# FFN up projections: the high weights times high and low activations in one product of 512 columns

**Trace summary.** How to read it: one execution, slowest core, us unless ns; L and a number is a source line. 1 busy time by engine, 2 the same in 40 slices (tenths; PEclk the granted TensorE clock), 3 DMA queues, 4 the chain that set the end, 5 groups by cost and what they waited for, 6 DMA issues and landing times.

```text
span 1782.6 us, 35585 instructions
## 1 busy us (share of the span) xinstructions
PE 1763.1 (99%) x14304; PEld 1719.1 (96%) x14304; DVE 1249.8 (70%) x1811; ACT 1001.0 (56%) x1494; POOL 82.2 (5%) x138
## 2 busy tenths in 40 slices
PE   8999999999999999999999999999999999999998
PEld 7999999999999998999999999999999999999997
DVE  7667868766787886787876687798555776565555
ACT  5676555655655566655566755566443655355343
POOL 2000000011000013000000000003000020000000
PEclk9999999999999999999999999999999999999999
DMA  9445655543565545565554456556555544436552
GB/s 298 151 143 159 198 187 161 182 139 122 166 203 182 168 168 166 166 202 182 167 191 139 147 175 204 181 176 199 187 181 178 167 165 140 167 111 204 180 179 93
DMA packets 238423, 306.34 MB, mean 172 GB/s; under 512 B 13698, under 2 KB 212916, under 8 KB 238268
## 3 DMA queue, kind: packets, MB, share of 16 engines
q1 hardware_dynamic: 236692, 300.27, 51.9%
q0 software_dynamic: 1504, 4.28, 0.7%
q10 hardware_dynamic: 104, 0.07, 0.0%
HBM read 303.53 MB, written 1.07 MB: 171 GB/s over the span
## 4 chain that ended last, share of the span: by engine, by line
PE 94%; ACT 3%; DVE 2%; issue 1%; DMA 0%; DVEq 0%; ACTq 0%
PE ps L1002 29%; PE ps L1003 29%; PE ps L1004 29%; PE ps L1167 1%; ACT sb_w_hi L831 1%; DVE sb_w_lo L1544 1%; PE ps L1187 0%; PE ps L1254 0%; PE ps L1217 0%; PE ps L1204 0%; PE ps L1159 0%; PE ps L1015 0%; PE ps L1281 0%; DMA sb_work<-in_x 0%; PE ps L1242 0%
## 5 line engine op out<-in xcount | busy, mean ns | idle before, releaser
L1002 PE MATMUL ps<-sb_a_hi,sb_w_hi 128*128 128x256 f32 x3120 | 894.0, 287 | 6.9 <-ACT sb_a_hi L878 3.1
L1003 PE MATMUL ps<-sb_a_lo,sb_w_hi 128*128 128x256 f32 x3120 | 884.3, 283 | 0.0
L1004 PE MATMUL ps<-sb_a_hi,sb_w_lo 128*128 128x256 f32 x3120 | 884.1, 283 | 0.0
L1544 DVE TENSOR_TENSOR sb_w_lo<-sb_raw,sb_w_hi 128x2048 fp32r<-128x2048 f32 x283 | 646.8, 2291 | 328.8 <-ACT sb_w_hi L831 328.5
L831 ACT ACTIVATE sb_w_hi<-sb_raw 128x2048 fp32r<-128x2048 f32 x283 | 538.3, 1906 | 242.8 <-PE ps L1004 233.9
L1002 PEld LDWEIGHTS ps<-sb_a_hi,sb_w_hi 128*128 128x128 f32 x3120 | 599.7, 192 | 16.5 <-issue 10.1
L1003 PEld LDWEIGHTS ps<-sb_a_lo,sb_w_hi 128*128 128x128 f32 x3120 | 599.9, 192 | 0.8
L1004 PEld LDWEIGHTS ps<-sb_a_hi,sb_w_lo 128*128 128x128 f32 x3120 | 599.8, 192 | 0.0
L1002 PE MATMUL ps<-sb_hh,sb_w_hi 128*128 128x256 f32 x912 | 257.1, 282 | 0.0
L1003 PE MATMUL ps<-sb_hl,sb_w_hi 128*128 128x256 f32 x912 | 256.8, 282 | 0.0
L1004 PE MATMUL ps<-sb_hh,sb_w_lo 128*128 128x256 f32 x912 | 256.6, 281 | 0.0
(11 more groups left out here) (232 smaller groups left out, 1435.1 us busy)
## 6 DMA issues: line engine op xcount, KB each, us to landing
sb_raw<-in_ffn_w_up SPq DMA_DIRECT2D x102, 1024.0 KB, 5.4
sb_raw<-in_ffn_w_down SPq DMA_DIRECT2D x66, 1024.0 KB, 4.9
sb_raw<-in_da_w_qkv SPq DMA_DIRECT2D x24, 1024.0 KB, 6.4
sb_raw<-in_ffn_w_gate SPq DMA_DIRECT2D x22, 1024.0 KB, 5.3
sb_raw<-in_w_o SPq DMA_DIRECT2D x16, 1024.0 KB, 4.9
sb_raw<-in_sb_w_qkv SPq DMA_DIRECT2D x12, 1024.0 KB, 5.2
sb_raw<-in_xa_wkv SPq DMA_DIRECT2D x8, 1024.0 KB, 5.3
sb_raw<-in_w_in SPq DMA_DIRECT2D x8, 1024.0 KB, 5.6
```

The costliest lines, as they stand in the source:

```text
L1002: pe.matmul(o, hi1, hi2, start=start, stop=False, skip_group_check=True)
L1003: pe.matmul(o, hi1, lo2, start=False, stop=False, skip_group_check=True)
L1004: return pe.matmul(o, lo1, hi2, start=False, stop=stop, skip_group_check=True)
L1544: dve.tensor_tensor(w_lo[:, a % RING, :], raw[:, a % RING, :], w_hi[:, a % RING, :].bitcast(F32), ALU.subtract).then_inc(lo_ready, 1)
```

**Starting point.**

| | before |
|---|---|
| time, median of 3 | 1784.57 us |
| profiled execution, own time | 1784.35 us |
| span of its trace | 1782.6 us |
| TensorE matmul busy | 1763.1 us (99%), 14304 instructions |
| VectorE busy | 1249.8 us (70%) |
| ScalarE busy | 1001.0 us (56%) |
| DMA queue q1 | 300.27 MB, 51.9% of 16 engines |
| chain that ended last | PE 94%, ACT 3%, DVE 2%, issue 1% |
| mean granted TensorE clock | 0.997 |

**Task.**

```python
SEQ, D_MODEL, D_FF, D_FF_2, CONV_W = 256, 1024, 2752, 2816, 3

def conv_gated_ffn(h, w_up, conv_w, conv_b, w_down):      # 4 times
    u = h @ w_up                                          # 256 x 1024 @ 1024 x 5504
    C = u.shape[-1]
    u = lax.conv_general_dilated(u, conv_w[:, None, :].astype(u.dtype), window_strides=(1,),
                                 padding=[(CONV_W - 1, 0)], dimension_numbers=('NWC', 'WIO', 'NWC'),
                                 feature_group_count=C) + conv_b
    gate, val = jnp.split(u, 2, axis=-1)
    return (jax.nn.silu(gate) * val) @ w_down

def swiglu(h, w_gate, w_up, w_down):                      # twice
    return (jax.nn.silu(h @ w_gate) * (h @ w_up)) @ w_down

x = x + conv_gated_ffn(rmsnorm(x, ffn_norm[layer]), ...)
```

**Modification.** In the steps 2 to 9 of each FFN the first two products become one: the same high weights against a tile that holds high and low activations side by side, 512 columns into one whole bank. The third product, low weights by high activations, adds 256 columns to the second half of that bank. Gate and value of a chunk now take a bank each, so a step uses all four banks. The two halves of a bank have to be added: ScalarE copies the second half (of gate and value together, 128 x 512) to SBUF, VectorE adds it to the first half in PSUM, and a second VectorE instruction multiplies by 1/rms. Bank release follows the addition; TensorE waits for the chunk of the step before in place of the chunk two steps before.

```diff
--- before.py
+++ after.py
@@ -72,7 +72,7 @@
 
 def plan():
 
-    c = dict(n=0, u=0, f=0, stat=0, sqs=0, scaled=0, tree=0, x=4, hd=0, sg=0, rg=0, tk=0, mix=0, fill=[0, 0])
+    c = dict(n=0, u=0, f=0, stat=0, sqs=0, scaled=0, tree=0, x=4, hd=0, sg=0, rg=0, tk=0, us=0, mix=0, fill=[0, 0])
     out = []
 
     def stat(ph):
@@ -122,7 +122,7 @@
 
     def ffn(F, wup, wdown, conv, dst, stat):
         ph = dict(kind="ffn", bias_used=c["sg"], index=c["hd"] // NSTEP, F=F, act=0, fill=c["fill"][0] - 1, n=c["n"],
-                  u=c["u"], f=c["f"], hd=c["hd"], up=wup, down=wdown, conv=conv, dst=dst, stat=stat, x=c["x"])
+                  u=c["u"], f=c["f"], hd=c["hd"], up=wup, down=wdown, conv=conv, dst=dst, stat=stat, x=c["x"], wide=True, us=c["us"])
         if conv == DEPTH - 1:
 
             ph["mem"] = dict(gain=G_MEM, act=1, fill=c["fill"][1])
@@ -132,6 +132,7 @@
         c["u"] += NCH
         c["f"] += NCH
         c["hd"] += NSTEP
+        c["us"] += 2 * (NSTEP - 3) if ph["wide"] else 0
         c["x"] += 4 if dst == "x" else 0
 
     def qkv(w, nq, nk, nv, k="k"):
@@ -199,8 +200,8 @@
         w_hi = sb("w_hi", [P, RING, BE], F32R)
         w_lo = sb("w_lo", [P, RING, BE], F32R)
         x = sb("x", [P, KC, T])
-        a_hi = [sb(f"a_hi{i}", [P, KC, T], F32R) for i in range(2)]
-        a_lo = [sb(f"a_lo{i}", [P, KC, T], F32R) for i in range(2)]
+        a_hl = [sb(f"a_hl{i}", [P, 2, KC, T], F32R) for i in range(2)]
+        a_hi, a_lo = [t[:, 0, :, :] for t in a_hl], [t[:, 1, :, :] for t in a_hl]
         qT = sb("qT", [P, KC, T])
         kT = sb("kT", [P, KC, T])
         v = sb("v", [P, QB, D])
@@ -228,6 +229,7 @@
         eps_t = sb("eps_t", [P, 2])
 
 
+        u_low = work[:, 3072:4096].rearrange("p (c h t) -> p c h t", c=2, h=2)
         us = work[:, 0:1024].rearrange("p (c h t) -> p c h t", c=2, h=2)
         acc = work[:, 1024:2048].rearrange("p (c h t) -> p c h t", c=2, h=2)
         sil = work[:, 2048:2560].rearrange("p (c t) -> p c t", c=2)
@@ -298,6 +300,8 @@
         half_done = sem("half_done")
         bank_done = sem("bank_done")
         u_free = sem("u_free")
+        us_ready = sem("us_ready")
+        low_copied = sem("low_copied")
         x_ready = sem("x_ready")
         act_hi = [sem(f"act_hi{i}") for i in range(2)]
         act_lo = [sem(f"act_lo{i}") for i in range(2)]
@@ -428,6 +432,19 @@
 
             return s0 == NSTEP - 1 and ph["F"] == F1
 
+        def wide(ph, s0):
+
+            return ph["wide"] and 2 <= s0 < NSTEP - 1
+
+        def wide_parts(ph, c, e):
+
+            low = wide_bank(ph, 0, c)
+            return PS[:, low:low + 2, e * T:(e + 1) * T]
+
+        def wide_bank(ph, part, c):
+
+            return 4 + (ph["u"] + 2 * c + part) % 4
+
         def rows(ph, s0, c):
 
             return slice(HD, P) if packed(ph, s0) and c else slice(0, P)
@@ -945,7 +962,10 @@
                                 return
                             u = ph["u"] + 2 * s0 + c
                             f = ph["f"] + 2 * s0 + c
-                            act.wait_ge(u_free, u + 1 + 2 * s)
+                            if wide(ph, s0):
+                                act.wait_ge(us_ready, ph["us"] + 2 * (s0 - 2) + c + 1 + 2 * s)
+                            else:
+                                act.wait_ge(u_free, u + 1 + 2 * s)
                             if f >= 2:
                                 act.wait_ge(hid_ready, f - 1 + 2 * s)
                             ps = rows(ph, s0, c)
@@ -956,8 +976,21 @@
                                                scale=cw[ps, bass.ds(at + rw + 64 * s, 1)],
                                                bias=cw[ps, bass.ds(at + rb + 64 * s, 1)]).then_inc(conv_acc, 1)
 
+                        def copy_low(c):
+
+                            if not wide(ph, s0):
+                                return
+                            if c == 0:
+                                act.wait_ge(half_done, ph["hd"] + s0 + 1 + s)
+                            else:
+                                act.wait_ge(blocks_done, b + 2 + 3 * s)
+                            act.wait_ge(u_free, ph["u"] + 2 * s0 + c - 1 + 2 * s)
+                            act.activation(u_low[:, c, :, :], wide_parts(ph, c, 1), ACT.Copy).then_inc(low_copied, 1)
+
+                        copy_low(0)
                         newest_tap(0)
                         split(b + (3 if packed(ph, s0) else 4), s)
+                        copy_low(1)
                         newest_tap(1)
                         for c in range(2):
                             f, ps = ph["f"] + 2 * s0 + c, rows(ph, s0, c)
@@ -965,7 +998,10 @@
                                 act.wait_ge(conv_t0, 2 * f + 1 + 4 * s)
                                 src = acc[ps, c, 0, :]
                             else:
-                                act.wait_ge(u_free, ph["u"] + 2 * s0 + c + 1 + 2 * s)
+                                if wide(ph, s0):
+                                    act.wait_ge(us_ready, ph["us"] + 2 * (s0 - 2) + c + 1 + 2 * s)
+                                else:
+                                    act.wait_ge(u_free, ph["u"] + 2 * s0 + c + 1 + 2 * s)
                                 act.wait_ge(hid_ready, f - 1 + 2 * s)
                                 src = us[ps, c, 0, :]
                             act.activation(sil[ps, c, :], src, ACT.Silu).then_inc(sil_ready, 1)
@@ -1344,6 +1380,12 @@
                 def up_product(s0, part, c, k):
                     u, wl, cs = ph["u"] + 2 * s0 + c, weights(up_block(ph, s0, part), KC), slice(c * P, (c + 1) * P)
 
+                    if wide(ph, s0):
+                        o = PS[:, wide_bank(ph, part, c), :]
+                        pe.matmul(o.rearrange("p (e t) -> p e t", e=2), wl[0][:, k, cs], a_hl[a][:, :, k, :], start=k == 0,
+                                  stop=False, skip_group_check=True)
+                        return pe.matmul(o[:, T:2 * T], wl[1][:, k, cs], a_hi[a][:, k, :], start=False, stop=k == KC - 1,
+                                         skip_group_check=True)
                     return product(UB[u % 4][:, part * T:(part + 1) * T], wl[0][:, k, cs], wl[1][:, k, cs],
                                    a_hi[a][:, k, :], a_lo[a][:, k, :], k == 0 and part == 0, k == KC - 1)
 
@@ -1375,7 +1417,11 @@
                             first = s0 == 0 and part == 0
                             c, k = (i % 2, i // 2) if first else (i // KC, i % KC)
                             u = ph["u"] + 2 * s0 + c
-                            if part == 0 and k == 0 and u >= 4:
+                            if wide(ph, s0) and s0 == 2 and k == 0:
+                                pe.wait_ge(u_free, u - 3 + max(part, c) + part * c)
+                            elif wide(ph, s0 - 1) and part == 0 and k == 0:
+                                pe.wait_ge(u_free, u - 1 + 2 * s)
+                            elif part == 0 and k == 0 and u >= 4:
                                 pe.wait_ge(u_free, u - 3 + 2 * s)
                             if first and c == 0:
                                 wait_slice(k)
@@ -1391,7 +1437,7 @@
                     for part in range(2):
                         b, u = up_block(ph, s0, part), ph["u"] + 2 * s0 + part
                         wait_block(pe, b)
-                        pe.wait_ge(u_free, u - 3)
+                        pe.wait_ge(u_free, u - (1 if ph["wide"] else 3))
                         wh, wl = weights(b, KC)
                         for h in range(2 - part):
                             cs = slice(h * P, (h + 1) * P)
@@ -1907,6 +1953,14 @@
                                                         ALU.mult)
                             ins.then_inc(u_free, 1)
                             return
+                        if wide(ph, s0):
+                            dve.wait_ge(low_copied, ph["us"] + 2 * (s0 - 2) + c + 1 + 2 * s)
+                            dve.tensor_tensor(us[:, c, :, :], wide_parts(ph, c, 0), u_low[:, c, :, :], ALU.add)\
+                                .then_inc(u_free, 1)
+                            dve.wait_ge(u_free, u + 1 + 2 * s)
+                            dve.tensor_tensor(us[:, c, :, :], us[:, c, :, :], both(r_all[:, 0, :]), ALU.mult)\
+                                .then_inc(us_ready, 1)
+                            return
                         dve.tensor_tensor(us[:, c, :, :], pairs(UB[u % 4]), both(r_all[:, 0, :]), ALU.mult).then_inc(u_free, 1)
 
                     def older_taps(c):
```

**Effect.** The kernel now needs 2.0% more time.

The changed kernel takes 1819.74 us, the median of 4 runs (1818.95 to 1820.34), beside 1784.61 us of the kernel before on the same chip: a ratio of 1.0195, 95% interval 1.0183 to 1.0207. It is 35 us slower. The span of the profiled execution went from 1782.6 to 1818.2 us.

The account below looks back on a forecast made before the run. TensorE bounded the FFN steps; after the change the VectorE and ScalarE chain, 18.5 us against 17.0, would limit convolution FFNs: 22 us longer for four, plain FFNs keeping their 3 us saving, giving 1803 us, range 1782 to 1822.

Parts of the forecast that it names:

- VectorE and ScalarE would become the limit in the convolution FFNs: In four convolution FFNs: their chain takes 18.5 us a step, above TensorE's 17.0, making the four 22 us longer.
- the plain ones would gain: The two plain FFNs, which have no taps, keep their saving of 3 us.
- the chain grows by 1.3 us for two more VectorE instructions: Each of two takes gets a second VectorE instruction of about 0.65 us, 1.3 us added to the chain.
- 1.05 us for the wait on the copy: The second take waits for ScalarE's low copy, made only after its split, and starts about 1.05 us later.
- the chain's own period was 16.2 us: Before the change, VectorE and ScalarE needed 16.2 us between two takes of a second chunk, 1 us under TensorE's period.
- 4.6 us of slack carry the first steps: Low down weights were ready 4.6 us before use: 2.3 go at once, the rest in two steps, before losses start.
- the bank release, 5 us early, would not bind: Banks are released 5 us early, so TensorE should not be held by them.
- a merged pair saves 0.006 us: On TensorE, one 512-column product replaces two of 256: 0.238 less 0.232, 0.006 us a pair, 9 us over 1536 pairs.

**Why the prediction had the direction right and half the size.**

The main cause, stated outright: VectorE and ScalarE form one serial loop per step of a convolution FFN. Free of TensorE it took 15.14 us before and takes 17.67 us now, while TensorE needs 17.2 us before and 16.8 now. With the loop slower than TensorE, the down weights' low parts come late, and TensorE waits for them in every step. With the added copy and the second VectorE instruction put beside the old 256-column products and the old banks the kernel took 1825.35 us, so that work alone is enough for the whole loss. With the second VectorE instruction left out of the changed kernel it took 1777.26 us, so neither products nor banks hold it back. With only the second chunk's copy moved ahead of ScalarE's long split it took 1787.63 us. The first of the two takes 1.4 us off the loop and the second 1.1 us (16.24 and 16.57 us a step), and either puts it below TensorE's 16.8, and nearly the whole loss goes.

The points of the prediction:

- **That VectorE and ScalarE would become the limit in the convolution FFNs, and the plain ones would gain: right.** The four lost 38.8 us, the two gained 5.0. The plain FFNs have no taps, and there TensorE never waited.
- **That the chain grows by 1.3 us for two more VectorE instructions and by 1.05 us for the wait on the copy: right, 0.2 us low in all.** The trace has 0.73 us for each instruction (0.72 to the start of the second and 0.61 on, against 0.60 before) and 3.77 us in place of 2.68 from the end of the first chunk's take (the start of the low part of the hidden values behind it) to the start of the second chunk's, 1.09 us more. 2 x 0.73 + 1.09 = 2.55, and 17.67 - 15.14 = 2.53. With the copy ahead of the split the second take did not wait, the loop took 16.57 us, and the kernel 1787.63.
- **That the chain's own period was 16.2 us: wrong by 1.1 us.** The stretch read for it contained a wait of ScalarE's split for TensorE, so it was not free. A stretch of the same FFN 30 us earlier has no such wait and gives 15.14. The new period was therefore 15.14 + 2.53 = 17.67 and not 18.5, and an ordinary middle step lost 0.4 us against before, not 1.3. The six middle steps cost 9.3 us over the four FFNs.
- **That 4.6 us of slack carry the first steps: wrong.** That slack was read in a step in which the loop had caught up. At the first wide step it has not: in the kernel before the low part was ready near 181.2 us (half of the pair of splits that began at 178.89) and was used at 181.66. An FFN starts with the loop behind, and before the change it caught up by 17.2 - 15.1 = 2 us a step. After the change TensorE waited 0.9 to 1.0 us for the low part at once, and 0.5 to 0.7 us for a bank before that; the first steps cost 7.3 us in all.
- **What the prediction left out: the end of each FFN.** The last up step is packed and has only 14.3 us of work for TensorE. Before, the slack built up by then let it run at that speed. Now it took 17.6 us, the loop's pace: 13.0 us over four FFNs, the largest single term. The part behind it cost another 9.2 us. In the first, second and fourth FFN the granted clock fell during the 3.0 us of waiting, and TensorE then ran 5.8, 6.1 and 3.1 us at the 1.2 GHz level without idling again. Its matmuls started 0.213 us apart there in place of 0.119, which by an estimate from these two distances costs 2.6, 2.7 and 1.4 us of the 2.9, 2.8 and 1.5 that these parts lost. In the third no drop of the clock is recorded; TensorE waited 0.96 and 0.50 us more and the part lost 2.1 us all the same.
- **That the bank release, 5 us early, would not bind: right but for one wait in each convolution FFN.** With only the shorter lookahead put into the kernel before, it took 1785.28 us, ratio 1.0001. In the changed kernel TensorE waited 2.5 us for banks in all, at the first wide steps, where the loop was behind; the loss was as large with the old banks and the added work.
- **That a merged pair saves 0.006 us: half of what it was.** In the plain FFN three matmuls of 256 columns took 0.360 us and the 512-column product with the 256-column one behind it 0.348 us, so 0.012 a pair; a step went from 17.21 to 16.8 us. The size for 512 columns came from products with activations as the weights, and the shorter distance behind the second product was not in it.

The sum: 7.3 + 9.3 + 13.0 + 9.2 - 5.0 = 33.8 us, of 35.6 in the span. The forecast of 1803 us was 17 us low and its range held the time, partly by luck, because two errors partly cancelled: a loss per step taken three times too large, and a start and an end of each FFN that were not counted.

What the low clock costs on balance was not tried: the third FFN's last part had none and lost 2.1 us by waiting, so at the full clock the others may have waited as well.

**What to carry to other kernels.**

Where one engine is 99% busy, compare its time per step with the free period of the loop that the other engines make with one another, and read that period from a stretch in which none of them waits for the busy engine. Busy shares do not tell it: VectorE was at 81% in the window in which it and ScalarE held TensorE back. Then look at the shortest step and at the first one, since slack is built up in long steps and spent in short ones; and place a small copy on which another engine waits ahead of a long instruction whose result is not needed at once (here 32 us for one swap).

**What the runs showed that was not expected.**

- A 256-column product starts its successor after 0.119 to 0.120 us in a row of its kind, and after 0.117 us when it alternates with 512-column ones. The 512-column ones took 0.230 us in some steps and 0.236 in others: 0.236 in most steps of the first convolution FFN, 0.230 in most steps of the first plain FFN. What makes the difference was not tried.
- Behind a VectorE instruction of 128 x 512 the next one starts after 0.60 to 0.61 us where it does not wait for the first, but after 0.72 us where it does (204.24 to 204.96 above). The Trainium skill, page "VectorE: DVE Perf Modes", section "The DRAIN you can't avoid", found that eight copies took the same time with a semaphore after each as with one after the last. Between this addition and the multiplication that waits for it the trace shows some 0.12 us, so here the measurement decides. The Trainium skill, same page, section "The TRN2 errata — SBUF-src ops pay a fixed extra latency per instruction", gives (N + 151)/0.96 ns for a float32 two-tensor addition, 691 ns at 512 elements. Here the trace agrees: the addition, with one operand in PSUM, has a mean of 687 ns, and the multiplication, with both in SBUF, 692 ns.
- In the idle times of 3.0 us at the end of the convolution FFNs the granted clock fell to the 1.2 GHz level in three of the four (for 6.8, 6.8 and 3.4 us), and not in the third. With the added work beside the old products, a drop of 3.4 us came within the waits of 3.0 to 3.1 us at the same place or up to 0.9 us behind them, in all four.
